# The output product of a hybrid block, computed by Strassen's scheme instead of tile by tile

## What was changed

Each tile of `merged` (128 features x 512 rows) from the lower half of the features is paired with one from the upper half, and the output columns are paired likewise (`QC` = 256 columns, 4 groups). For each pair of tiles, a unit, TensorE forms seven products of half size (each two row blocks of 128 by 256 columns, three matmuls each) in seven banks. GpSimd forms the operand sums of the merged tiles and of the weights, and adds the products that are shared between quarters; VectorE adds the others into the output rows `hrow`, into which x is loaded beforehand. The first and the last unit have their own order of products. The gates, weights and merged tiles of the branch stage are taken in an order that completes pairs, and the third branch's operand sits in `uh` and `ul` instead of buffers of its own.

```diff
+QC = 256
+GROUPS = D // (2 * QC)
+UNITS = GROUPS * KW
+ORDER = (1, 2, 3, 6, 7, 4, 5)
+FIRST = (3, 2, 6, 4, 5, 1, 7)
+LAST = (1, 6, 7, 5, 4, 2, 3)
+PIECE = {1: 0, 3: 1, 2: 2, 5: 3, 7: 4, 6: 5, 4: 6}
+X_PART, Y_PART = slice(0, 3), slice(3, 7)
...
+    def output_weights(n):
+        g, t = divmod(n, KW)
+        if n == 0:
+            sp.wait_ge(k.gb_st0, 8 * KW)
+            sp.wait_ge(k.gb_st1, 8 * KW)
+        if n < 3:
+            sp.wait_ge(k.w_hi, 2 * (B_OUT - 2) + n + 1)
+        wait(sp, k.w_sum, 3 * (n - 2))
+        wait(sp, k.w_lo, x_part(n - 3) if n > 2 else 0)
+        for half in range(2):
+            row = (t + KW * half) * P
+            sp.dma_start(k.wr[:, n % 3, 2 * half:2 * half + 2, :],
+                         k.w_out[row:row + P, :].rearrange("p (h c) -> p h c", h=2)[:, :, g * QC:(g + 1) * QC]).then_inc(k.w_in_half[n % 3], 16)
...
+    for n, m in enumerate(TAIL_ROWS):
+        sp.wait_ge(k.x_scale, NT + n + 1)
+        sp.wait_ge(k.h_fg, 12 + 2 * n + 1)
         sp.dma_start(k.out[m * P:(m + 1) * P, 0:W], k.hrow[:, m, 0:W]).then_inc(k.o_st, 16)
-        sp.wait_ge(k.h_fg, 3 * NT + 2 * m + 2)
+        sp.wait_ge(k.h_fg, 12 + 2 * n + 2)
         sp.dma_start(k.out[m * P:(m + 1) * P, W:D], k.hrow[:, m, W:D]).then_inc(k.o_st, 16)
...
+    def merged_sums(i):
+        lo, hi, s = k.merged[:, i, :], k.merged[:, KW + i, :], k.sraw
+        if i == 0:
+            pool.wait_ge(k.g_lo, 3 * KW)
+        tt = pool.tensor_tensor
+        tt(s[:, 0, i, :], lo[:, QC:S], hi[:, QC:S], ALU.add).then_inc(k.m_sum, 1)
+        pool.wait_ge(k.m_sum, 4 * i + 1)
+        tt(s[:, 1, i, :], s[:, 0, i, :], lo[:, 0:QC], ALU.subtract).then_inc(k.m_sum, 1)
+        tt(lo[:, QC:S], lo[:, 0:QC], lo[:, QC:S], ALU.subtract).then_inc(k.m_sum, 1)
+        pool.wait_ge(k.m_sum, 4 * i + 2)
+        tt(s[:, 2, i, :], hi[:, 0:QC], s[:, 1, i, :], ALU.subtract).then_inc(k.m_sum, 1)
+    def weight_sums(n):
+        w, y = k.wr[:, n % 3, :, :], k.wyr[n % 2]
+        pool.wait_ge(k.w_in_half[n % 3], 8 * B_OUT + 32 * (n // 3 + 1))
+        if n < 2:
+            pool.wait_ge(k.w_used, 2 * (B_OUT - 1 + n))
+        else:
+            pool.wait_ge(k.w_used, y_part(n - 2))
+        tt = pool.tensor_tensor
+        tt(y[:, 3:5, :], w[:, 1:3, :], w[:, 0:1, :].to_broadcast([P, 2, QC]), ALU.subtract).then_inc(k.w_sum, 1)
+        pool.wait_ge(k.w_sum, 3 * n + 1)
+        tt(y[:, 5, :], w[:, 2, :], y[:, 3, :], ALU.add).then_inc(k.w_sum, 1)
+        pool.wait_ge(k.w_sum, 3 * n + 2)
+        tt(y[:, 6, :], y[:, 5, :], w[:, 3, :], ALU.subtract).then_inc(k.w_sum, 1)
+    def add_shared(g, part):
+        last = g == GROUPS - 1
+        rows, half, v = ((0, 1, k.gk0), (1, 1, k.t3), (1, 0, k.t3), (0, 0, k.gk1))[part]
+        if part == 0:
+            pool.wait_ge(k.o_p1, g + 1)
+            pool.wait_ge(k.xr_in, 64 * (g + 1))
+        if last:
+            wait(pool, k.o_ev, (0, 7 * g + 2, 7 * g + 4, 7 * g + 6)[part])
+        else:
+            pool.wait_ge(k.o_ev, 7 * g + (1, 5, 6, 7)[part])
+        o = quarter(k, rows, half, g)
+        pool.tensor_tensor(o, o, halves(v[:, 0:S]), ALU.add).then_inc(k.o_add, 1)
...
+    weight_sums(0)
+    weight_sums(1)
+    pool.wait_ge(k.mrg, 2 * KD)
+    pool.dma_start(k.fg[:, :], k.final_g.partition_broadcast(P)).then_inc(k.fg_in, 16)
+    merged_sums(6)
+    weight_sums(2)
+    merged_sums(7)
+    for n in range(2, UNITS):
+        if n + 1 < UNITS:
+            weight_sums(n + 1)
+        g, t = divmod(n, KW)
+        if t == KW - 1:
+            add_shared(g, 0)
+        elif t == 0 and g:
+            add_shared(g - 1, 1)
+            add_shared(g - 1, 2)
+        elif t == 1 and g:
+            add_shared(g - 1, 3)
+    for part in range(1, 4):
+        add_shared(GROUPS - 1, part)
...
-    def output(c, kb, half, m):
-        b = B_OUT + 4 * c + kb
-        slot = b % 2
-        pe.wait_ge(k.w_lo, 2 * b + half + 1)
-        for n in (2 * half, 2 * half + 1):
-            t = 4 * kb + n
-            if m == 0 and c == 0:
-                pe.wait_ge(k.m_lo, t + 1)
-            a, w = bass.ts(m, P), bass.ts(n, S)
-            mm = mm3(pe, ps[4 * (c % 2) + m][:, :], k.uh[:, t, a], k.ul[:, t, a],
-                     k.wh[slot][:, w], k.wl[slot][:, w], t == 0, t == KD - 1)
-        return mm
-    for c in range(4):
-        if c == 1:
-            pe.wait_ge(k.mrg, 2 * KD)
-        wait(pe, k.h_s, 4 * (c - 1))
-        for kb in range(4 if c < 3 else 2):
-            for half in range(2):
-                for m in range(NT):
-                    mm = output(c, kb, half, m)
-                    if kb == 3 and half and m < 3:
-                        mm.then_inc(k.o_ps, 1)
+    def operand(p, t):
+        a1, a2 = slice(0, QC), slice(QC, S)
+        if p in (1, 2, 4, 7):
+            tile = t if p in (1, 7) else KW + t
+            a = a1 if p in (1, 2) else a2
+            return k.uh[:, tile, a], k.ul[:, tile, a]
+        s = {5: 0, 6: 1, 3: 2}[p]
+        return k.sxh[:, s, t, :], k.sxl[:, s, t, :]
+    def product(n, p, last_x, last_y):
+        g, t = divmod(n, KW)
+        r = ORDER.index(p)
+        bank = ps[(7 * g + r) % 8]
+        if p in (1, 2, 3):
+            pe.wait_ge(k.w_lo, x_part(n))
+        else:
+            pe.wait_ge(k.w_lo, y_part(n))
+        if g == 0:
+            pe.wait_ge(k.m_lo, operand_count("low" if p in (1, 7) else "high" if p in (2, 4) else "sums", t))
+        if n == 0:
+            wait(pe, k.mrg, {4: 2 * KD - 2, 5: 2 * KD - 1}.get(p, 2 * KD - 3 if p == 7 else 0))
+        elif t == 0 and r == 0:
+            if g == 1:
+                pe.wait_ge(k.mrg, 2 * KD)
+            wait(pe, k.o_ev, 7 * (g - 1))
+        elif t == 0 and r == 1:
+            pe.wait_ge(k.o_p1, g)
+        elif t == 0:
+            pe.wait_ge(k.o_ev, 7 * (g - 1) + r - 1)
+        after_x = t == KW - 1 and n < UNITS - 1 and p == ORDER[ORDER.index(last_x) + 1]
+        after_unit = t == 0 and r == 0 and g
+        hi, lo = operand(p, t)
+        wh, wl = k.wph[n % 2][:, PIECE[p], :], k.wpl[n % 2][:, PIECE[p], :]
+        for i in range(2):
+            a, o = slice(i * P, (i + 1) * P), bank[:, i * QC:(i + 1) * QC]
+            mm = pe.matmul(o, hi[:, a], wh, start=t == 0 and i == 0, stop=False)
+            if i == 0 and (after_x or after_unit):
                 mm.then_inc(k.w_used, 1)
-    for m in range(3):
-        for half in range(2):
-            output(3, 2, half, m)
-    for m in range(3):
-        for half in range(2):
-            mm = output(3, 3, half, m)
-        mm.then_inc(k.o_ps, 1)
-    for kb in (2, 3):
-        for half in range(2):
-            output(3, kb, half, 3).then_inc(k.w_used, 1)
+            pe.matmul(o, hi[:, a], wl, start=False, stop=False)
+            mm = pe.matmul(o, lo[:, a], wh, start=False, stop=t == KW - 1 and i == 1)
+        if t == KW - 1:
+            mm.then_inc(k.o_ps, 1)
+        elif p in (last_x, last_y):
+            mm.then_inc(k.w_used, 1)
+    for n in range(UNITS):
+        order = product_order(n)
+        last_x = [p for p in order if p in (1, 2, 3)][-1]
+        last_y = [p for p in order if p > 3][-1]
+        for p in order:
+            product(n, p, last_x, last_y)
...
+    def weights_x(n):
+        act.wait_ge(k.w_in_half[n % 3], 8 * B_OUT + 32 * (n // 3 + 1))
+        if n < 2:
+            act.wait_ge(k.w_used, 2 * (B_OUT - 1 + n))
+        else:
+            act.wait_ge(k.w_used, x_part(n - 2))
+        act.activation(k.wph[n % 2][:, X_PART, :], k.wr[:, n % 3, 1:4, :], ACT.Copy).then_inc(k.w_hi, 1)
+    def weights_y(n):
+        act.wait_ge(k.w_sum, 3 * n + 3)
+        if n > 1:
+            act.wait_ge(k.w_used, y_part(n - 2))
+        act.activation(k.wph[n % 2][:, Y_PART, :], k.wyr[n % 2][:, Y_PART, :], ACT.Copy).then_inc(k.w_hi, 1)
+    def first_product(g):
+        act.wait_ge(k.o_ps, 7 * g + 1)
+        wait(act, k.o_add, 4 * g)
+        act.activation(k.gk0[:, :], ps[7 * g % 8][:, :], ACT.Copy).then_inc(k.o_p1, 1)
...
+    for n, m in enumerate(TAIL_ROWS):
+        row_squares(GROUPS - 1, m)
+        act.wait_ge(k.x_sq, 4 + n)
+        act.activation(k.stat[:, 8 + m:9 + m], k.stat[:, m:m + 1], ACT.Sqrt, bias=col["eps"], scale=1 / D).then_inc(k.roots, 1)
+        act.wait_ge(k.roots, 2 * n + 4)
+        act.activation(k.hrow[:, m, 0:3 * QC], k.hrow[:, m, 0:3 * QC], ACT.Copy, scale=k.stat[:, 16 + m:17 + m]).then_inc(k.x_scale, 1)
...
+    g = GROUPS - 1
+    sixth(g)
+    seventh(g, 7 * g + 1)
+    fifth_shared(g)
+    dve.wait_ge(k.xr_in, 64 * (g + 1))
+    fifth_rows(g)
+    fourth(g)
+    third(g)
+    second(g)
+    for n, m in enumerate(TAIL_ROWS):
+        scalar = k.stat[:, 16 + m:17 + m]
+        dve.wait_ge(k.h_sq, 13 + n)
+        dve.reduce_sum(stat[:, m:m + 1], k.ssq[:, m, :], AX_X).then_inc(k.x_sq, 1)
+        dve.wait_ge(k.roots, 2 * n + 3)
+        dve.reciprocal(scalar, stat[:, 8 + m:9 + m]).then_inc(k.roots, 1)
+        dve.wait_ge(k.roots, 2 * n + 4)
+        dve.wait_ge(k.h_fg, 12)
```

(253 more changed lines are left out.)

21 lines of the change are left out of this document (14 added, 7 removed).

## The program it belongs to

```python
def reference(x, mem, norm_g, w_in, ..., w_out, final_g):      # S = 512 rows, D = 2048
    h = x
    u = rmsnorm(h, norm_g)
    proj = u @ w_in
    ...                       # three branches: gated delta rule, S5, memory cross-attention
    merged = gates[:, :, 0] * p_a + gates[:, :, 1] * p_b + gates[:, :, 2] * p_c
    h = h + merged @ w_out    # (512 x 2048) @ (2048 x 2048): the product that the change rewrites
    return rmsnorm(h, final_g)
```

## Baseline

| | |
|---|---|
| median of three runs | 2103.16 us (2102.09 to 2103.23) |
| profiled execution, span | 2102.2 us |
| TensorE busy | 2072.2 us (99%), granted clock full in every slice |
| VectorE, ScalarE, GpSimd busy | 59%, 38%, 35% |
| first matmul of the output product, about | 1920 us |
| last matmul ends | 2094.1 us |
| from there to the end of the span | 8.1 us |
| ScalarE high part, 128 x 1024, in the last 200 us | 1.06 us each |
| VectorE low part, 128 x 1024, in the last 200 us | 1.22 us each |
| VectorE output add, 128 x 512 from a bank | 0.69 us each |

### Profiler output for the unedited kernel

The page is one execution under the profiler, slowest core; times in us unless marked ns, Lnnn a source line. Parts: engine busy times, 40 slices in busy tenths (PEclk is TensorE's granted clock), DMA queues, the critical chain, the costliest instruction groups (busy, mean ns, idle before and its releaser), DMA issues.

```text
span 2102.2 us, 30578 instructions
## 1 busy us (share of the span) xinstructions
PE 2072.2 (99%) x12076; PEld 1687.8 (80%) x12076; DVE 1245.4 (59%) x1739; ACT 804.9 (38%) x1055; POOL 745.1 (35%) x555
## 2 busy tenths in 40 slices
PE   6999999999999999999999999999999999999998
PEld 6789888887787787877878778777778888888886
DVE  6543243348779597795978959776433435454333
ACT  5433232344444443434434344453242222222223
POOL 0000000028577485774857748567201000100000
PEclk9999999999999999999999999999999999999999
DMA  8244343443433434334343343443356565553334
GB/s 257 62 125 131 105 130 90 115 118 97 118 101 96 119 96 116 101 99 120 95 114 102 104 115 100 110 116 101 105 165 205 171 188 151 175 152 110 114 123 148
DMA packets 382913, 260.63 MB, mean 124 GB/s; under 512 B 23769, under 2 KB 351810, under 8 KB 382146
## 3 DMA queue, kind: packets, MB, share of 16 engines
q1 hardware_dynamic: 364146, 203.16, 35.6%
q0 software_dynamic: 11408, 43.00, 6.0%
q10 hardware_dynamic: 7232, 12.72, 1.6%
HBM read 223.17 MB, written 27.28 MB: 119 GB/s over the span
## 4 chain that ended last, share of the span: by engine, by line
PE 95%; DVE 2%; DMA 1%; ACT 1%; issue 1%; POOLq 0%; ACTq 0%; DVEq 0%
PE bank L450 29%; PE bank L452 28%; PE bank L451 28%; PE bank L1089 1%; PE bank L848 1%; PE bank L863 1%; DMA yst<-s_out 1%; PE bank L971 1%; PE bank L983 1%; DVE wl L444 1%; PE bank L1038 0%; PE bank L1079 0%; PE bank L944 0%; PE bank L1052 0%; PE bank L1027 0%
## 5 line engine op out<-in xcount | busy, mean ns | idle before, releaser
L450 PE MATMUL bank<-uh,wh 128*128 128x512 f32 x2048 | 828.2, 404 | 3.3 <-DVE wl L444 2.9
L452 PE MATMUL bank<-uh,wl 128*128 128x512 f32 x2048 | 799.4, 390 | 0.0
L451 PE MATMUL bank<-ul,wh 128*128 128x512 f32 x2048 | 799.0, 390 | 0.0
L444 DVE TENSOR_TENSOR wl<-raw,wh 128x1024 fp32r<-128x1024 f32 x352 | 468.7, 1334 | 495.8 <-ACT wh L436 494.2
L436 ACT ACTIVATE wh<-raw 128x1024 fp32r<-128x1024 f32 x352 | 370.6, 1058 | 558.1 <-DMA raw<-in_w_in_dram 185.9
L450 PEld LDWEIGHTS bank<-uh,wh 128*128 128x128 f32 x2048 | 384.7, 188 | 92.3 <-issue 11.4
L452 PEld LDWEIGHTS bank<-uh,wl 128*128 128x128 f32 x2048 | 384.4, 188 | 83.3
L451 PEld LDWEIGHTS bank<-ul,wh 128*128 128x128 f32 x2048 | 385.2, 188 | 74.9 <-issue 2.9
L616 POOL DMA_DIRECT2D gated_c<-ox x8 | 4.3, 543 | 378.3 <-DVE ox L1780 377.8
L657 POOL TENSOR_TENSOR hr<-tcos,gr 128x512 f32<-128x512 f32 x32 | 51.7, 1617 | 199.4 <-DVE gi L2107 199.2
L1441 ACT ACTIVATE gk<-bank 128x512 f32<-128x512 f32 x48 | 28.7, 598 | 191.6 <-PE bank L452 191.5
(11 more groups left out here) (341 smaller groups left out, 2774.7 us busy)
## 6 DMA issues: line engine op xcount, KB each, us to landing
raw<-in_w_in_dram SPq DMA_DIRECT2D x224, 512.0 KB, 3.9
raw<-in_w_kv_mem_dram SPq DMA_DIRECT2D x32, 512.0 KB, 4.0
raw<-in_w_out_dram SPq DMA_DIRECT2D x32, 512.0 KB, 3.6
gates<-gk ACTq DMA_DIRECT2D x48, 256.0 KB, 4.3
gates<-gates POOLq DMA_DIRECT2D x24, 512.0 KB, 4.7
raw<-in_s_w_glu_dram SPq DMA_DIRECT2D x16, 512.0 KB, 4.0
raw<-in_w_br_c_dram SPq DMA_DIRECT2D x16, 512.0 KB, 4.0
raw<-in_w_br_a_dram SPq DMA_DIRECT2D x16, 512.0 KB, 3.9
```

What stands on the lines that cost most here:

```text
L444: dve.tensor_tensor(k.wl[slot][:, c], k.raw[slot][:, c], k.wh[slot][:, c].bitcast(F32), ALU.subtract).then_inc(k.w_lo, 1)
L450: pe.matmul(o, ah, bh, start=start, stop=False)
L451: pe.matmul(o, ah, bl, start=False, stop=False)
L452: return pe.matmul(o, al, bh, start=False, stop=stop)
```

## Expected

TensorE was taken as the limit of the output stage. 2103.2 - 16.0 (shorter matmuls) + 2 (TensorE waits) + 10.5 (longer tail) = 2099.7 us, with a little for waits before short products 2100 us; range 2094 to 2110 us.

## On the chip

Change in run time: +0.94%.

The changed kernel took 2121.64 us (median of 4, 2120.93 to 2124.04) against 2102.62 us for the kernel before in the same runs: a ratio of 1.0094, 95% interval 1.0082 to 1.0106. It is slower by 19 us.

What follows compares the result with a forecast made beforehand.

Steps and rivals of the forecast that it cites:

- The chain of sums, high part and low part: Output stage, GpSimd then ScalarE then VectorE: about 5.3 us with the waits, against 7 us available, so it holds.
- the slow rival: Output stage: GpSimd at 2.03 us per 512 columns, some 12 us of TensorE stalls, 2110 us; slower by over 0.2%: 0.21.
- TensorE's waits: Output stage, around its start and at the three group boundaries: 2 us of waits together.
- The 1344 matmuls of 256 columns at 0.118 us: Output stage on TensorE: 158.1 us in place of 174.1 us for 768 matmuls of 512 columns, 16.0 us less.
- The tail: Behind the last matmul: 8.1 us before, 10.5 us longer after, from three more exposed row blocks and one more add.
- The term for a row block: Tail: square, sum, root, reciprocal and scaling take 3.26 us per row block; three more exposed blocks are 9.8 us.
- one more add: Tail, behind the last products: one further add of 0.68 us, included in the 10.5 us.

## Review

### Why the prediction was wrong

The forecast was 2100 us, range 2094 to 2110, no change the likeliest; measured were 2121.6 us, 19 us slower than before.

**The main cause.** GpSimd's weight sums and VectorE's subtractions for the low parts of the weights both read their operands from SBUF, and where the two meet, each is lengthened by the other. A unit is a pair of tiles with its seven products, 42 matmuls, 4.9 us on TensorE. Side by side the three sums of a unit took 4.1 us and VectorE's 1024 columns 1.58 us; with the low parts moved to ScalarE the sums took 2.8 us (medians of 1.316, 0.745 and 0.747 us). Undisturbed, VectorE's 0.95 and 1.22 us (768 and 1024 columns) and the 2.8 us of sums add up to 5.0 us, all of the 4.9 us of a unit, before shared adds, row gains and splits of the merged tiles. TensorE lost 29.6 us in the stage: 187.7 us from first to last matmul, for 158.1 us of matmuls; 27.1 of the 29.6 hang on the weight sums. Without the weight sums the stage took 160.6 us and the kernel 2095.53 us; with the sums kept and only the low parts on ScalarE (without the subtraction) 165.3 us and 2100.48 us. Take away either partner and most of the loss goes.

The Trainium skill, page "SBUF — State Buffer", section "Who interferes with whom", says that a VectorE instruction with two SBUF inputs contends with a GpSimd instruction that reads SBUF, and its section "SBUF: two separate sides" calls the shared port pair an exclusive lock held for the whole instruction. The trace agrees: a sum that started inside a subtraction took 2.18 us instead of 1.31, the next subtraction 2.07 us instead of 0.95. The first of these sections also says that a VectorE instruction with at most one SBUF input, outside its 2-port modes, does not contend with GpSimd. The trace agrees: VectorE's adds from a PSUM bank stayed at 0.68 us (mean in the stage) while GpSimd was busy for 156 of the 187.7 us, and one of GpSimd's shared adds took 1.30 us beside three of them.

**The chain of sums, high part and low part was put at 5.3 us (two GpSimd operations at 1.31 us, then 1.06 and 1.22 us) against 7 us that were free, and was said to hold.** This is the step that failed. The sums are three operations, 2.8 us undisturbed. The durations were those of GpSimd with little beside it, and VectorE's 1.22 us was from a stage in which GpSimd computed nothing. The change puts both into the same few microseconds. The row of 2.03 us for 512 columns was in hand and was used only for the slow rival, and there for GpSimd alone: VectorE's own stretching was not priced. The trace of the kernel before had that too: the same subtraction of 1024 columns, 1.22 us in the output stage, took 1.41 us on average between 400 and 1700 us, where GpSimd works (groups of VectorE by line: busy us, mean ns):

```profile
L444 DVE TENSOR_TENSOR wl<-raw,wh 128x1024 fp32r<-128x1024 f32 x204 | 288.3, 1414 | 162.8 <-ACT wh L436 161.5
```

In the changed kernel, in a turn at 2050 us, the chain took 7.8 us. The forecast put TensorE's waits at 2 us, where 29.6 us were lost.

**Waiting or working?** A third place in turn for the summed weights and their low parts, which lets GpSimd start a unit earlier (the high parts kept two places), gained 7.3 us of the stage (180.4 us; the kernel 2115.31 us). The same load on GpSimd, on data that no product needs, still left a stage of 176.5 us and 2112.34 us, 16 us over the stage without sums: VectorE's subtractions stretched to 1.94 and 1.51 us. So more than half of the 27 us comes from the load itself, without any dependence on the sums. About 5 of these 16 us came through the shared adds, which stood behind that load in GpSimd's order while ScalarE waited for them, up to 8.8 us at a time. The other 11 us of the 27 go with the chain that needs the sums; that these parts simply add up is not shown.

**The 1344 matmuls of 256 columns at 0.118 us were to take 16.0 us off.** Right: without the weight sums the stage is 174.3 - 160.6 = 13.7 us shorter than before, the shared adds and the waits in front of 224 products included.

**The tail was to get longer by 10.5 us.** Right in kind, too large: it grew by 8.2 us, from 8.1 to 16.3. The kernel before with its four row blocks ending close together had 14.9 us behind its last matmul and took 7.5 us longer. The term for a row block was mis-sized: 2.30 us, not 3.26, as the timeline after shows (start us, us, instruction). Before, VectorE's scaling of a row block and the add of the next stood in front of the next square; now all adds are done, and the square follows ScalarE's scaling of 768 columns. Three times 2.30 is 6.9 us; the other 1.3 us are more than the 0.68 us put down for one more add.

```profile
2109.27 0.75 DVE L2603 SCALAR_TENSOR_TENSOR hrow<-hrow,stat,fg 128x512 f32<-128x512 f32 x1
...
2111.57 0.75 DVE L2603 SCALAR_TENSOR_TENSOR hrow<-hrow,stat,fg 128x512 f32<-128x512 f32 x1
```

**The slow case that was named**, GpSimd at 2.03 us per 512 columns with 12 us of stalls and 2110 us, came true for GpSimd (4.1 us of sums in a unit), but the loss was priced at less than half: it left VectorE's instructions at their undisturbed length.
